# Three small SBUF tiles moved from the end of the layout to its middle, the large working tiles shifted by up to 1,152 bytes

### What does this kernel compute?

```python
def reference(x, ...):
    x = first_block(x, ...)      # RMS norm, w_in, two attentions, gates, w_out, squared-ReLU FFN, RMS norm
    return second_block(x, ...)

def second_block(x, c, ctx, c_ctx, w_mod, b_mod, ...):
...
        sh1, sc1, g1, sh2, sc2, g2 = modulation(c, w_mod[i], b_mod[i])
        csh1, csc1, cg1, csh2, csc2, cg2 = modulation(c_ctx[None], w_mod[i], b_mod[i])
        hx = modulate(rms_norm_2(x, norm1_g[i]), sh1, sc1)
...
        x = x + g1 * mix_x
        hx2 = modulate(rms_norm_2(x, norm2_g[i]), sh2, sc2)
        x = x + g2 * conv_glu_ffn(hx2, w_up[i], ffn_dw_w[i], ffn_dw_b[i], w_down[i])
    return rms_norm_2(x, final_g)

def modulation(cvec, w_mod, b_mod):
    m = jax.nn.silu(cvec) @ w_mod + b_mod
    return jnp.split(m[:, None, :], 6, axis=-1)
```

### Which lines change?

Four lines that place tiles are rewritten. `cst_r` (256 words per partition) moves from the end of the layout to the place behind `vec`. The reserve `small` grows from 704 to 736 words and now holds `silu_c` and `gains` too, and `mod` moves 16 words within it. Everything placed behind `vec` moves up: `rstd`, `sq_acc`, `tmp_v`, `tmp_s` and `small` by 256 words (1,024 bytes), all that is placed from `spare` and `pool` on by 288 words (1,152 bytes). `raw`, `w_hi`, `w_lo`, `h_hi`, `h_lo`, `X`, `cst` and `vec`, and the tiles that are overlaid on them, stay where they are.

```diff
@@ build @@
     cst = place("cst", [P, C_ALL], F32)
     vec = place("vec", [P, V_ALL], F32)
+    cst_r = place("cst_r", [P, 2 * P], F32R)
     rstd_at = mark["at"]
...
     small_at = mark["at"]
-    small = place("small", [P, 704], F32)
+    small = place("small", [P, 736], F32)
     spare = mark["at"]
     mark["at"] += 3968
     pool = mark["at"]
...
-    mod = place("mod", [P, 64], F32, small_at + 632)
-    END = pool + 22648
-    cst_r = place("cst_r", [P, 2 * P], F32R, END)
-    gains = place("gains", [P, 24], F32, END + 256)
-    silu_c = place("silu_c", [P, 16], F32, END + 280)
+    silu_c = place("silu_c", [P, 16], F32, small_at + 632)
+    mod = place("mod", [P, 64], F32, small_at + 648)
+    gains = place("gains", [P, 24], F32, small_at + 712)
```

### What did one profiled run look like?

The page is one execution under the profiler, slowest core; times in us unless marked ns, Lnnn a source line. Parts: engine busy times, 40 slices in busy tenths (PEclk is TensorE's granted clock), DMA queues, the critical chain, the costliest instruction groups (busy, mean ns, idle before and its releaser), DMA issues.

```text
span 1738.7 us, 22108 instructions
## 1 busy us (share of the span) xinstructions
PE 1642.6 (94%) x7980; PEld 1351.9 (78%) x7980; DVE 1119.2 (64%) x1764; ACT 716.2 (41%) x1231; POOL 165.8 (10%) x187
## 2 busy tenths in 40 slices
PE   6979889998999999999989999999899899999997
PEld 5867677665888888888877777888678888888886
DVE  6465588887666676663578378998665744444446
ACT  5234685555444232322344234444633433232233
POOL 0001310000040000000000990000000000000000
PEclk9989899999999999999999999999999999999998
DMA  4226761111264555552213321222232233333332
GB/s 157 97 77 188 163 123 37 49 63 37 84 242 157 181 196 182 196 166 82 78 57 121 97 73 56 57 54 62 73 127 71 88 97 97 97 97 97 97 97 97
DMA packets 49825, 185.43 MB, mean 107 GB/s; under 512 B 6912, under 2 KB 9216, under 8 KB 47312
## 3 DMA queue, kind: packets, MB, share of 16 engines
q1 hardware_dynamic: 39456, 136.76, 24.2%
q0 software_dynamic: 10288, 47.60, 9.5%
HBM read 172.23 MB, written 6.85 MB: 103 GB/s over the span
## 4 chain that ended last, share of the span: by engine, by line
PE 68%; DVE 14%; ACT 4%; issue 3%; DMA 0%; ACTq 0%; SPq 0%; DVEq 0%
PE ps L1968 17%; PE ps L1969 16%; PE ps L1970 16%; DVE w_lo L1161 1%; PE ps L2204 1%; PE ps L2165 1%; PE ps L2370 1%; PE ps L2371 1%; PE ps L2372 1%; PE ps L2205 1%; PE ps L2206 1%; ACT w_hi L649 1%; PE ps L2427 1%; PE ps L2190 1%; PE ps L2145 1%
## 5 line engine op out<-in xcount | busy, mean ns | idle before, releaser
L1968 PE MATMUL ps<-h_hi,w_hi 128*128 128x512 f32 x1024 | 408.3, 399 | 33.6 <-DVE w_lo L1184 13.1
L1970 PE MATMUL ps<-h_hi,w_lo 128*128 128x512 f32 x1024 | 401.3, 392 | 0.0
L1969 PE MATMUL ps<-h_lo,w_hi 128*128 128x512 f32 x1024 | 401.0, 392 | 0.0
L1161 DVE TENSOR_TENSOR w_lo<-raw,w_hi 128x1024 fp32r<-128x1024 f32 x169 | 213.3, 1265 | 98.3 <-ACT w_hi L649 78.7
L1968 PEld LDWEIGHTS ps<-h_hi,w_hi 128*128 128x128 f32 x1024 | 193.9, 189 | 82.6 <-DVE w_lo L1184 13.1
L1969 PEld LDWEIGHTS ps<-h_lo,w_hi 128*128 128x128 f32 x1024 | 194.0, 189 | 41.3 <-issue 2.2
L1970 PEld LDWEIGHTS ps<-h_hi,w_lo 128*128 128x128 f32 x1024 | 193.5, 189 | 41.1
L582 ACT ACTIVATE w_hi<-raw 128x1024 fp32r<-128x1024 f32 x129 | 135.6, 1052 | 167.5 <-DMA raw<-in_panels 167.4
L1968 PE MATMUL ps<-f_hi,w_hi 128*128 128x512 f32 x408 | 164.7, 404 | 0.0
L1969 PE MATMUL ps<-f_lo,w_hi 128*128 128x512 f32 x408 | 159.1, 390 | 0.0
L1970 PE MATMUL ps<-f_hi,w_lo 128*128 128x512 f32 x408 | 159.0, 390 | 0.0
(11 more groups left out here) (416 smaller groups left out, 3096.0 us busy)
## 6 DMA issues: line engine op xcount, KB each, us to landing
raw<-in_panels SPq DMA_DIRECT2D x252, 512.0 KB, 3.6
wm<-in_w_mod POOLq DMA_DIRECT2D x16, 1536.0 KB, 7.7
scratch_r<-r POOLq DMA_DIRECT2D x8, 320.0 KB, 9.5
X<-in_x SPq DMA_DIRECT2D x4, 512.0 KB, 7.8
bias<-scratch_c POOLq DMA_DIRECT2D x8, 256.0 KB, 9.2
kd<-k_hi POOLq DMA_DIRECT2D x16, 128.0 KB, 3.7
kd<-k_lo POOLq DMA_DIRECT2D x16, 128.0 KB, 5.8
bias<-scratch_r POOLq DMA_DIRECT2D x8, 256.0 KB, 3.0
```

Of the source, the lines that this page charges most:

```text
L1161: dve.tensor_tensor(w_lo[:, n % RING], raw[:, n % RING], w_hi[:, n % RING].bitcast(F32), ALU.subtract)\
L1968: pe.matmul(out, w_hi[:, u, b, :], hi[:, k, :N], start=start, stop=False)
L1969: pe.matmul(out, w_hi[:, u, b, :], lo[:, k, :N], start=False, stop=False)
L1970: ins = pe.matmul(out, w_lo[:, u, b, :], hi[:, k, :N], start=False, stop=stop)
```

### What were the times without the change?

| what | before |
|---|---|
| time, median of 3 runs (lowest to highest) | 1740.54 us (1735.52 to 1741.82) |
| time of the profiled execution, and its span | 1740.54 us, 1738.7 us |
| granted TensorE clock, mean | 0.982 |
| TensorE matmuls, busy | 1642.6 us (94% of the span), 7980 |
| VectorE, busy | 1119.2 us (64%), 1764 instructions |
| ScalarE, busy | 716.2 us (41%), 1231 instructions |
| GpSimd, busy | 165.8 us (10%), 187 instructions |
| DMA | 185.43 MB, mean 107 GB/s |

### Faster or slower?

Slower: a run takes 0.57% more time than it did.

The kernel after the change takes 1748.24 us (median of 6, 1747.34 to 1752.08), the kernel before 1739.76 us in the same comparison. The ratio is 1.0057, with a 95% interval of 1.0040 to 1.0075: the change makes the kernel slower by 0.6%, some 8 to 10 us (7 to 13 us by the interval). One of the six executions before took 4151.66 us; without it their median is 1738.97 us, and the difference 9.3 us. The profiled execution took 1747.78 us, its span is 1746.0 us, and the mean granted clock is 0.982, as before.

The account below looks back on a forecast made before the run. The prediction took TensorE as the bound, with 68% of the chain that ended last; 0 us removed and 0 us added, uncertainty about 1 us, gave no change, 1739.5 us, range 1734.5 to 1744.5 us.

Parts of the forecast that it names:

- The tiles that the diff names by itself: Mask matmuls 7.1 us, modulation products 47.7 us, context norm 3.8 us: said to carry little, with nothing irregular to be cured.
- The strongest way to a slower end: Engines conflict over memory: 1224 f matmuls 2% (8 ns) longer, 9.8 us, time 1750 us; slower by over 0.5% given 0.05.
- the comparison of equal shapes from both kinds of place: 128x512 matmuls: f_hi 390 ns, h_hi 392; VectorE writes: pt_lo 688 ns, X 690; address shows by no more than 0.5%.
- the uncertainty of about 1 us for the f matmuls: Matmuls over f: 2 ns times 408 is 0.8 us for one of their three lines, taken as about 1 us.

### Why was the prediction wrong?

The forecast was no change, 1739.5 us with a range of 1734.5 to 1744.5 us; the kernel took 1748.24 us. The main cause: the change moved `f_hi` and `f_lo` by 1,152 bytes, 4.5 times 256, while the ring of weights stayed. TensorE streams these two tiles in the first matmul of the first block's feed-forward and in the down projection of the second block's; it streams others that moved with them (`qs`, `q2`, `yc`) in the projections behind the attentions and the convolution. At the new distance from the weights a 128x512 matmul starts 233.0 ns after the one before it instead of 226.7 ns, with the granted clock at 1.00 in both. With the odd 128 bytes of that shift alone, the kernel took 1750.1 us, ratio 1.0057, the same ratio as the whole change; with the other 1,024 bytes alone, it took 1738.84 us, ratio 0.9996.

What was right:
- TensorE sets the time, and no instruction, transfer or wait was added. The chain has the same shares, and VectorE's subtraction that writes `f_lo`, a moved tile, kept its median of 693 ns.
- The tiles that the diff names by itself (`cst_r`, `silu_c`, `gains`) carry nothing. Moving `cst_r` alone changed no time, and neither did the new places of the other two once the distance of `f_hi` was a multiple of 256 again.
- The strongest way to a slower end was named as the matmuls that stream `f_hi` or `f_lo` (the f matmuls) 2% longer, 9.8 us in all, at 1750 us. Their pace became 2.8% slower, and the kernel ended at 1748.24 us. It got far too small a chance, 0.05. It named the right matmuls, but gave engines in conflict over the memory as the cause, and that is not what the trace shows: the slow pace stands in a moment when no other engine works and nothing is transferred. That the number came so near is in part luck, since it took 8 ns for each of 1224 matmuls, where 6.3 ns for each of 1608 are lost at most.

The step that failed was the comparison of equal shapes from both kinds of place. The forecast argued that a matmul over `f_hi`, which shifts, takes 390 ns and one over `h_hi`, which stays, 392 ns, so that the address shows in no duration by more than 0.5%. Those two tiles lay far apart but alike: both began at a multiple of 256 bytes from `w_hi`. The comparison held constant exactly what the change then altered. It showed that a distance of 88,064 bytes between the two costs nothing, and could not show what 128 bytes cost. With all tiles 128 bytes higher the kernel took 1737.94 us, ratio 0.9988, so it is no matter of absolute address. With the ring of weights alone left where it was and all else 128 bytes higher, the matmuls that stream `h_hi` and `h_lo` went from 226.6 to 232.4 ns a step, and the time rose by 21.5 us. With `f_hi` and all that moves with it 256 bytes higher, and `silu_c`, `mod` and `gains` in the middle of the layout, it was 1738.98 us in one run, as before.

The sum closes roughly: 1.2 us for 192 f matmuls makes 7.7 us for 1224. The matmuls against panels over `q2` (192), `qs` (96) and `yc` (96), which moved as far, are 384 more, 2.4 us at the same rate of 6.3 ns each. That makes at most 10.1 us, against 8.5 us between the medians, 9.3 us without a stray execution of 4151.66 us before, and 9.9 us by the ratio.

Two smaller slips. The way to a slower end priced a matmul by its duration, 0.39 us, where one starts every 0.227 us; a duration longer by 5 ns went with a step longer by 6.3 ns. And the uncertainty of about 1 us for the f matmuls held 2 ns times 408 for one of their three lines only; all three would make 2.4 us.

The mechanism inside the chip is not shown. The weights of the next matmul are loaded while the present one streams, both are reads of SBUF, and the load itself keeps its 188 ns while the step grows. The slow pace stands in a window of 1.03 us in which VectorE, ScalarE and GpSimd are idle and the DMA share is 0.00. A clash between TensorE's own two reads fits this, but no run took one of the reads away, and it does not by itself explain why matmuls of 256 columns are not slowed at the same distance. The Trainium skill, page "TensorE: Matmul & The Clock Gate", section "Step-by-step: what each phase is for", states that "Loading the next tile's weights doesn't steal SBUF read bandwidth from the running matmul". By that rule the distance between the two tiles would cost nothing, as I forecast; here the distance alone changed the pace by 2.8%, so in this kernel the measurement decides against the rule if the clash is indeed between these reads. The page "SBUF — State Buffer" of the Trainium skill, section "SBUF: two separate sides", states that only the port pair shared by VectorE and GpSimd causes contention among engines. The trace agrees in so far as no other engine was needed for the loss.

### What carries over to other kernels?

A shift of tiles with no change of instructions is not free by default. Where TensorE is never kept waiting, work out the distance in bytes of each streamed tile from its weights, before and after, and look at what is left modulo 256: here 0 was the fast case, and 128 and 192 cost 2.8 to 3% of the pace of a 128x512 float32 matmul that loads new weights each time. Other remainders were not measured. And before two rows are used to argue that a property does not matter, check that they differ in that property.

### What did the runs show of the hardware that I had not expected?

The penalty belongs to the long stream. The matmuls over 256 columns of the same f tiles, by tile, in the kernel before, after the change, and with the moved tiles 192 bytes higher than before:

```profile
L1990 PE MATMUL ps<-f_hi,w_hi x48: 277/283/466, 1706.7 to 1724.9; 128*128 128x256 f32 x48
```

```profile
L1989 PE MATMUL ps<-f_hi,w_hi x48: 279/281/470, 1713.9 to 1732.1; 128*128 128x256 f32 x48
```

```profile
L1990 PE MATMUL ps<-f_hi,w_hi x48: 276/276/471, 1715.1 to 1732.9; 128*128 128x256 f32 x48
```

Their median is 283, 281 and 276 ns. Where TensorE does not wait, the starts follow one another by 119.9, 118.6 and 113.5 ns. So the distances that slow the stream of 512 columns by 6 ns a step do not slow this one, and the shift by 192 bytes made it faster, in the one profile taken. This is not so for every tile of that shape: the matmuls over `hc_hi`, which has moved by the same 192 bytes, have a median of 281 ns, against 283 in the kernel before:

```profile
L2289 PE MATMUL ps<-hc_hi,w_hi x32: 281/281/684, 892.9 to 910.5; 128*128 128x256 f32 x32
```

The best place for one shape need not be the best for another. Why is not shown.
